# Later splits of weight tiles 21 to 24, an earlier turn of the modulation, and gate blocks first in the second pair

**Trace summary.** The page is one execution under the profiler, slowest core; times in us unless marked ns, Lnnn a source line. Parts: engine busy times, 40 slices in busy tenths (PEclk is TensorE's granted clock), DMA queues, the critical chain, the costliest instruction groups (busy, mean ns, idle before and its releaser), DMA issues.

```text
span 372.0 us, 6130 instructions; the slowest of 8 cores (369.4 to 372.0 us)
## 1 busy us (share of the span) xinstructions
PE 351.8 (95%) x2396; PEld 313.7 (84%) x2396; DVE 261.8 (70%) x466; ACT 210.7 (57%) x402; POOL 60.4 (16%) x52
## 2 busy tenths in 40 slices
PE   0899997999999999999989999999999999999996
PEld 0897577788777777767679989999999999999996
DVE  1893119526897735945455999999999999697812
ACT  4792239732813338564775579677777776576200
POOL 0000000296206700000000003523222220000000
PEclk9999999999999999999989999999999999999999
DMA  7999996993698779996951856977867868739200
GB/s 182 334 340 345 344 310 212 288 312 112 181 320 299 203 203 264 256 302 181 273 181 58 240 214 194 310 234 229 226 224 235 222 225 236 227 131 318 103 12 21
DMA packets 21052, 84.62 MB, mean 227 GB/s; under 512 B 2448, under 2 KB 4128, under 8 KB 17824
## 3 DMA queue, kind: packets, MB, share of 16 engines
q1 hardware_dynamic: 20688, 81.98, 71.2%
q0 software_dynamic: 336, 2.26, 2.0%
HBM read 83.44 MB, written 0.79 MB: 226 GB/s over the span
## 4 chain that ended last, share of the span: by engine, by line
PE 77%; DMA 9%; SPq 4%; DVE 4%; ACT 4%; issue 2%; DVEq 0%; ACTq 0%
PE bank L1135 31%; PE bank L1137 13%; DMA ada<-in_w_ada 7%; PE bank L1127 7%; PE bank L1194 6%; PE bank L1032 5%; PE bank L1239 4%; PE bank L1082 3%; DMA w_raw<-in_weights 2%; SPq L381 2%; PE bank L1134 2%; ACT m L541 1%; SPq L389 1%; DVE w_lo L738 1%; PE bank L1109 1%
## 5 line engine op out<-in xcount | busy, mean ns | idle before, releaser
L738 DVE TENSOR_TENSOR w_lo<-w_raw,w_hi 128x1024 fp32r<-128x1024 f32 x80 | 97.3, 1243 | 26.5 <-ACT w_hi L488 26.5
L1135 PE MATMUL bank<-h,w_hi 128*128 128x388 f32 (+1 forms) x384 | 111.5, 362 | 0.6 <-DVE w_lo L738 0.4
L488 ACT ACTIVATE w_hi<-w_raw 128x1024 fp32r<-128x1024 f32 x90 | 91.1, 1049 | 10.9 <-DMA w_raw<-in_weights 10.9
L1137 PE MATMUL bank<-h,w_lo 128*128 128x194 f32 (+1 forms) x336 | 84.6, 252 | 0.0
L1135 PEld LDWEIGHTS bank<-h,w_hi 128*128 128x128 f32 x384 | 69.2, 189 | 2.0 <-issue 0.8
L1137 PEld LDWEIGHTS bank<-h,w_lo 128*128 128x128 f32 x336 | 64.1, 191 | 0.0
L481 POOL TENSOR_TENSOR w_lo<-w_raw,w_hi 128x1024 fp32r<-128x1024 f32 x10 | 26.4, 2639 | 151.7 <-ACT w_hi L488 151.7
L1135 PE MATMUL bank<-act_hl,w_hi 128*128 128x384 f32 x176 | 50.0, 358 | 0.0
L1137 PE MATMUL bank<-act_hl,w_lo 128*128 128x192 f32 x168 | 42.1, 250 | 0.0
L1135 PEld LDWEIGHTS bank<-act_hl,w_hi 128*128 128x128 f32 x176 | 32.5, 188 | 0.0
L1137 PEld LDWEIGHTS bank<-act_hl,w_lo 128*128 128x128 f32 x168 | 32.1, 191 | 0.0
(11 more groups left out here) (171 smaller groups left out, 631.6 us busy)
## 6 DMA issues: line engine op xcount, KB each, us to landing
w_raw<-in_weights SPq DMA_DIRECT2D x90, 512.0 KB, 5.5
ada<-in_w_ada SPq DMA_DIRECT2D x24, 1024.0 KB, 9.1
x_raw<-in_x_tok SPq DMA_DIRECT2D x12, 512.0 KB, 12.5
nb_s<-in_bias_s POOLq DMA_DIRECT2D x1, 1536.0 KB, 10.4
ts_raw<-in_tab_s SPq DMA_DIRECT2D x1, 768.0 KB, 10.0
own<-in_xt_own SPq DMA_DIRECT2D x1, 768.0 KB, 10.6
y_t<-y SPq DMA_DIRECT2D x8, 96.0 KB, 2.8
nb_p<-in_bias_p POOLq DMA_DIRECT2D x1, 384.0 KB, 12.9
```

The costliest lines, as they stand in the source:

```text
L488: act.activation(w_hi[s][:], w_raw[s][:], ACT.Copy).then_inc(w_hi_ready, 1)
L738: dve.tensor_tensor(w_lo[s][:], w_raw[s][:], w_hi[s][:].bitcast(F32), ALU.subtract).then_inc(w_ready["dve"], 1)
L1135: last = pe.matmul(out[:, 0:2 * n], w[0], both, start=start, stop=stop)
L1137: last = pe.matmul(out[:, 0:n], w[1], hi, start=False, stop=False)
```

**Timings so far.**

| what | us or share |
|---|---|
| time, median of 3 runs | 374.7 (373.95 to 375.02) |
| the profiled execution: its time, its span | 374.15, 372.0 (slowest core, 5) |
| spans of the eight cores | 369.4 to 372.0 |
| granted TensorE clock | 1.000 on six cores, 0.999 on core 0, 0.995 on core 5 |
| busy PE / DVE / ACT / POOL | 351.8 (95%) / 261.8 (70%) / 210.7 (57%) / 60.4 (16%) |
| chain that ended last | PE 77%, DMA 9%, SPq 4%, DVE 4%, ACT 4% |

**Computes.**

```python
mod = (jax.nn.silu(c) @ w_ada + b_ada)[:, None, :]
shift1, scale1, gate1, shift2, scale2, gate2 = jnp.split(mod, N_MOD, axis=-1)
h = rmsnorm(x, g_attn) * (1 + scale1) + shift1
u, q, k, v = jnp.split(h @ w_in, [512, 1024, 1536], axis=-1)
f_out = fourier_mix(u, w_fmix)                    # 2-D DFT, then a map per group
a_out = neighbourhood_attention(rmsnorm(q, g_q), rmsnorm(k, g_k), v, rpb)   # 8 heads of 64
mix = jnp.concatenate([rmsnorm(f_out, g_fout), rmsnorm(a_out, g_aout)], axis=-1) @ w_o
x = x + gate1 * mix
h2 = rmsnorm(x, g_ffn) * (1 + scale2) + shift2
ff = (jax.nn.silu(h2 @ w_gate) * (h2 @ w_up)) @ w_down      # D_FF = 2816
return x + gate2 * ff
```

**Patch.** In the loop of attention units 21, 22 and 23 are split at turns 10, 12 and 13 where they were split at 9, 10 and 11. Unit 24 had turn 13 and now has none: ScalarE does its high part after the attention mix, together with that of unit 25, and VectorE its remainder in the o loop at o = 1, next to that of unit 25. In turn 0 TensorE turns the second group of the modulation ahead of the last query sum. In the second gate and up pair the blocks of the gate unit (26) come first, those of the up unit (27) one block of h2 later. The first values tile waits for two key roots, and only its third block for the third root.

```diff
-        SPLIT_AT = {1: 15, 2: 16, 3: 17, 4: 18, 6: 19, 8: 20, 9: 21, 10: 22, 11: 23, 13: 24}
+        SPLIT_AT = {1: 15, 2: 16, 3: 17, 4: 18, 6: 19, 8: 20, 10: 21, 12: 22, 13: 23}
-        SECOND_AT = {5: (0, 1, 2), 6: (3, 4, 5), 7: (6, 7)}
+        GATE_AT, UP_AT = {5: range(6), 6: (6,), 7: (7,)}, {5: (), 6: range(5), 7: (5, 6, 7)}
...
                             if i == 0 and k == 0 and m == 0:
+                                pe.wait_ge(k_rooted, 2)
+                            if i == 0 and k == 0 and m == 2:
                                 pe.wait_ge(k_rooted, FT - 1)
                                 pe.wait_ge(hf_dve, 3)
...
                     if s == 0:
+                        turn_mod(1)
                         query_sums(FT - 1)
-                        turn_mod(1)
...
-                    for m in SECOND_AT.get(k, ()):
+                    if k in GATE_AT:
                         pe.wait_ge(x1_ready, 2 * 7)
-                        for i in range(2):
-                            gate_up(1, i, (m,))
+                        for i, blocks in enumerate((GATE_AT[k], UP_AT[k])):
+                            for m in blocks:
+                                gate_up(1, i, (m,))
```

**Forecast.** TensorE, busy 95% of the span, was taken as the bound. Gains of 1.4 us less 0.8 us lost in the o loop gave 0.6 us, plus 0.2 us for queueing: 373.9 us predicted, range 372.6 to 375.2.

**Outcome.** New time over old: 0.9927, so faster.

The changed kernel takes 372.17 us (median of 6 executions, 371.84 to 372.52) against 374.86 us beside it (6 executions, 373.95 to 377.71): ratio 0.9927, 95% interval 0.9901 to 0.9952. It is faster by 0.73%, about 2.7 us; the forecast was 373.9 us with a range down to 372.6 us. The profiled execution after took 372.37 us with a span of 370.2 us (core 4 the slowest).

A forecast was written before the change was run, and what follows sets the result against it.

The forecast's parts named there:

- the term for the late attention turns: Late attention: without ScalarE's 0.60 us wait for unit 21 and 1.06 us split, the modulation row copy comes 0.9 us earlier.
- queueing: Turns that no longer queue behind splits: 0.2 us gained, added to the net 0.6 us.
- The wait ahead of the values: Start of the values blocks: idle 0.42 us put down to the third key root; asking for two gains about 0.4 us.
- The earlier turn of the modulation: Last query sum: the turn fills its 0.36 us wait for squares, but VectorE is behind soon after; 0.1 us counted.
- The payback in the o loop: O loop: unit 24's remainder (1.22 us, VectorE) and ScalarE's split (0.3 us) delay h2 about 1.4 us; about 0.8 us lost.
- 0.58 us of slack: O loop: block 6 of h2, ready at 220.78 us, is used at 221.36 us, hiding 0.58 us of the delay.
- the wait of 0.41 us for unit 27: O loop: gate blocks first takes away this 0.41 us wait; no separate gain entered in the sum.
- The rival of the prediction: Next wait swallows the attention gain; VectorE's 1.22 us and ScalarE's 0.3 us reach TensorE whole: 376.0 us; slower given 0.13.

**Why the prediction was right in direction and too small in size.**

**The main cause of the gain.** The gain was 2.7 us where 0.8 us had been forecast. Its main part comes from the new turns of the splits in the attention loop. ScalarE splits each weight tile ("unit") as it comes; moving the splits of units 21 and 22 from turns 9 and 10 to turns 10 and 12 took waits for a DMA out of ScalarE's program, ahead of the softmax work of the next turns. ScalarE works in order: the Trainium skill, "Perfetto Trace Analysis", section "Tensor Engine Instruction (MATMUL, LD_WEIGHTS)", calls ScalarE, VectorE and GpSimd "strict FIFO", and the trace agrees, since with the old turns the exponentials stood behind a split that waited up to 1.93 us for its tile. TensorE's stretch from the end of the Fourier inputs to the last turn of the modulation took 10.68 to 13.01 us on the 24 cores traced with the old turns (mean 11.63), and 10.15 to 10.25 us on the cores traced with the new ones, whether the new turns stood alone or with the rest of the change. With a copy of 1.02 us put back in turn 9, on data that had landed, it was 10.63 us on every core: 0.48 us is the work, and the other 1.0 us of the mean and all of the spread are the landing. In every trace the load of unit 21 is issued 0.03 us into this stretch and lands 4.84 to 7.00 us into it; with the old turns ScalarE was ready for it at 4.98 us, with the new ones at 6.87 us. With everything but the new turns the ratio was 0.9985 (0.9954 to 1.0016).

**The step that failed: the term for the late attention turns, and the sum taken for one core.** The prediction read off one core that ScalarE had waited 0.60 us and worked 1.06 us, guessed that 0.9 us of this would reach TensorE, and added 0.2 us for queueing: 1.1 us. Measured on the traced cores it was 1.48 us in the mean (11.63 - 10.15), and 1.59 us on the very core it was read from, where ScalarE had also waited 0.20 us for unit 22. Worse, it treated the waits as a fixed cost. They differ from core to core and from execution to execution, 0 to 1.93 us for unit 21 alone, and the time is that of the slowest core of eight, so they count with their large values. What that is worth shows on the chip where the kernel before ran 24 times and the changed kernel, with unit 24 split inside the loop again, 5 times: the mean span of all cores fell by 1.8 us (371.16 to 369.34; the stretches add up to 1.6), the median time by 2.7 us (375.16 to 372.41). The 0.9 us between them are the slowest core coming nearer to the mean, and a sum over one core's rows can't hold them. That the landing alone does this was not shown: on that chip the median time lay above the mean span by 4.0 us with the kernel before, 4.2 with everything but the new turns and 3.6 with two key roots alone, against 3.4 with the new turns alone and 3.1 with them and unit 24 in the loop.

**The clock, which the prediction left out.** In two traces with the old turns a core that had idled in these turns then ran at clock 0.50: on core 5 of the kernel before (idle 0.48 us and 1.04 us of two stretches of 2 us) the next stretch took 7.94 instead of 6.55 us, so 1.4 us went on top. The levels fit the Trainium skill, "TensorE: Matmul & The Clock Gate", section "What's actually happening", which has two, 1.2 and 2.4 GHz, the lower as default; the traces of the kernel before and of the changed one agree, with 0.50 and 1.00 as the whole of it. (The trace with the copy put back, from another chip, has 0.81 as well.) Over the executions a mean clock of 0.996 or less was seen on 14 of 192 cores with the kernel before and 13 of 80 with all but the new turns, and on none of 48 with the changed kernel nor of 40 with unit 24 put back. It was also seen on 4 of 72 with the new turns alone and 8 of 80 with the two roots alone; in the one trace of the former that has it, the low clock lies in the first 30 us, which the change doesn't touch. The clock is not the main cause of the gain: in the 12 of 24 executions of the kernel before in which no core was that low, the median time was 374.97 us, against 375.16 us of all 24.

**The wait ahead of the values: right, and a little more.** TensorE's first product of the values waited for the third key root, and 0.4 us was forecast for asking for two. With the wait for two roots alone it is gone on all cores. It was 0.42 us on most, and 1.10 us on two of eight, where ScalarE made the root later: 0.59 us in the mean. The time of that kernel, ratio 0.997 (0.9942 to 0.9997), is too blurred to size it better.

**The earlier turn of the modulation: forecast as 0.1 us, measured as none.** The idle time of 0.36 us ahead of the last query sum went, but the next scores waited 0.67 instead of 0.21 us for VectorE; from the first scores to the end of the Fourier inputs the median core took 36.36 us before and 36.38 us after (mean 36.40 and 36.47).

**The payback in the o loop: the forecast of 0.8 us met 0.77 us by luck.** In that loop, behind attention, the residual and h2, the input of the gate and up products, are made block by block. The prediction said that unit 24's remainder on VectorE (1.22 us) and 0.3 us of ScalarE would delay h2 by 1.4 us (the two are 1.52 us), and that 0.58 us of slack would hide part. With the new turns alone the stretch from the first gate block to the last residual sum grew by 1.23 us: VectorE's remainder and nothing more, with no slack hidden. Gate blocks first then gave back 0.46 us (11.87 to 11.41), the wait of 0.41 us for unit 27 that the prediction had named but not counted; with the old splits it gave the same 0.45 us (10.64 to 10.19). That unit 24 is what is paid for was shown by splitting it in turn 13 again: the stretch fell to 10.20 us, but the last attention sum came 0.88 us later, and the ratio was 0.9928 (0.99 to 0.9956), no different from the change.

**The rival of the prediction did not come.** It had the attention gain swallowed by the next wait and 376.0 us (its two costs, 1.22 and 0.3 us, on 374.7 us make 376.2). The gain reached the modulation turn on all cores.

**What stays open.** The parts alone have ratios of 0.9965 (new turns), 0.9985 (all the others) and the whole 0.9927. That the whole is more than the product fits a maximum over cores, in which one source of late cores hides behind the other; the intervals are too wide to show it. The half microsecond by which the two profiled executions differ ahead of the values is not of the change: TensorE's work ahead of them ended at 99.73 us in the mean before, at 99.25 us after, and at 99.73 us again with unit 24 put back, a program that is the same up to there.

**What to carry to other kernels.**

An engine that works in order should not take up a transfer's data at the first place where that data could be there, if work of the critical path stands behind it: place it where the latest landing seen on any core is past. Here the new place, at 6.87 us, has no margin left: on two cores unit 21 landed at 6.93 and 6.94 us, and the turn of the modulation came 0.09 us later there. For a time that is the slowest of eight cores, read a wait on all eight and count its large values, not that of the core on the page. And when work is moved off one tight stretch, look at what runs there with no gap: a microsecond on VectorE in the o loop was paid in full.

**What the runs showed of the hardware that had not been expected.**

Two idle times of TensorE as short as 0.73 and 1.04 us, one soon after the other, were followed by about 3 us at half clock on one core, while another core with 1.20 and 0.71 us in the same turns, and one with 2.06 and 0.70 us in the run with two key roots alone, kept the full clock. So similar waits cost one core 1.4 us more than another. And the landing of the same 512 KB tile, against the moment at which ScalarE was ready for it in turn 9, came between no wait and 1.93 us late on the traced cores.
